# Decoder layer on eight cores: 128 moving columns in the query projection, and a new order of first gates, dot products, selections and the third pair

## What was changed

The order of three tables, the width of the queries' moving operand, one line on DVE and one product on PE:

```diff
-PE_ORDER = (("pair", 0, 1), ("pair", 1, 0), ("pair", 1, 1), ("tiles", 0, 8), ("pair", 2, 0),
-            ("tiles", 8, 12), ("pair", 2, 1), ("tiles", 12, 26), ("pair", 3, 0), ("tiles", 26, 30), ("pair", 3, 1),
-            ("tiles", 30, TILES))
+PE_ORDER = (("pair", 0, 1), ("pair", 1, 0), ("pair", 1, 1), ("tiles", 0, 12), ("pair", 2, 0), ("tiles", 12, 16),
+            ("pair", 2, 1), ("tiles", 16, 26), ("pair", 3, 0), ("tiles", 26, 30), ("pair", 3, 1), ("tiles", 30, TILES))
...
-DVE_ORDER = (("select", 0, 0), ("select", 0, 1), ("select", 1, 0), ("select", 1, 1), ("gates", 0), ("gates", 1),
...
+DVE_ORDER = (("select", 0, 0), ("select", 0, 1), ("select", 1, 0), ("gates", 0), ("backlog", 0, 4), ("select", 1, 1),
+             ("gates", 1), ("backlog", 4, 8), ("select", 2, 0), ("backlog", 8, 12), ("select", 2, 1),
+             ("backlog", 12, 16), ("gates", 2), ("backlog", 16, 18), ("select", 3, 0), ("backlog", 18, 22),
...
-        sb(ctx, "below_h1T", [P, KD, 2 * T])
-        h1T = sb(ctx, "h1T", [P, KD, T])
-        sb(ctx, "beside_h1T", [P, 2, 2, P])
+        h1T = sb(ctx, "h1T", [P, KD, P])
+        sb(ctx, "beside_h1T", [P, 2, KD, T])
...
-                    ins = nc.tensor.transpose(qb[2 + i][:, j * T:(j + 1) * T], h1[0:T, k * P:(k + 1) * P],
-                                              ident[0:T, 0:T])
+                    ins = nc.tensor.transpose(qb[2 + i][:, j * P:(j + 1) * P], h1[:, k * P:(k + 1) * P], ident)
...
-                        ins = mm(side_banks[j][side][:, 0:T], wqs[g][:, k, first:first + P], h1T[:, k, :],
+                        ins = mm(side_banks[j][side][:, 0:P], wqs[g][:, k, first:first + P], h1T[:, k, :],
...
             turn_h1(0)
+            keep_warm(pb[0], 1)
             pe.wait_ge(wq_first_in, 16)
...
-                    ins = run(qryT[:, j, side, :].rearrange("p (a t) -> p a t", a=2),
-                              bank[:, 0:T].unsqueeze(1).to_broadcast([P, 2, T]), ACT.Copy)
+                    ins = run(qryT[:, j, side, :], bank[:, 0:P], ACT.Copy)
...
             mask_scores(1)
+            count_weights(1)
...
             mask_scores(2)
-            count_weights(1)
             mask_scores(3)
```

More of the change, by code:

```diff
@@ new lines @@
+ACT_ORDER = (("pair", 0, 0), ("pair", 0, 1), ("pair", 1, 0), ("gates", 0), ("pair", 1, 1), ("tiles", 0, 4),
+             ("gates", 1), ("tiles", 4, 12), ("pair", 2, 0), ("tiles", 12, 14), ("gates", 2), ("tiles", 14, 16),
+             ("pair", 2, 1), ("tiles", 16, 26), ("pair", 3, 0), ("tiles", 26, 29), ("gates", 3), ("tiles", 29, 30),
+             ("pair", 3, 1), ("tiles", 30, 46), ("gates", 4), ("tiles", 46, TILES))
+DVE_ORDER = (("select", 0, 0), ("select", 0, 1), ("select", 1, 0), ("gates", 0), ("backlog", 0, 4), ("select", 1, 1),
+             ("gates", 1), ("backlog", 4, 8), ("select", 2, 0), ("backlog", 8, 12), ("select", 2, 1),
+             ("backlog", 12, 16), ("gates", 2), ("backlog", 16, 18), ("select", 3, 0), ("backlog", 18, 22),
+             ("select", 3, 1), ("backlog", 22, 30), ("gates", 3), ("tiles", 30, 36), ("select", 4, 0),
+             ("backlog", 36, 40), ("select", 4, 1), ("backlog", 40, 47), ("gates", 4), ("tiles", 47, TILES))
@@ L836, in _ @@
             run(lsd[:, 0:1], lmv[:, 1:2], ACT.Sqrt, bias=eps).then_inc(sd_ready, 1)
-            turned_h1 = [qb[2 + i][:, 0:HALF_K * T].rearrange("p (k t) -> p k t", k=HALF_K) for i in range(2)]
+            turned_h1 = [qb[2 + i][:].rearrange("p (k t) -> p k t", k=HALF_K) for i in range(2)]
             for i in range(2):
```

## The program it belongs to

```python
def _peer(h, w_query, sub_keys, w_down, w_up):
    qry = (xt @ w_query).reshape(T, PEER_HEADS, 2, PEER_KEY_DIM // 2)
    sc = jnp.einsum('thpc,hpkc->thpk', qry, sub_keys)       # 8 heads, 2 sides, 128 keys
    v1, i1 = lax.top_k(sc[:, :, 0], PEER_TOPK)              # top 16 on each side
    v2, i2 = lax.top_k(sc[:, :, 1], PEER_TOPK)
    ...
    best, pos = lax.top_k(cand, PEER_TOPK)                  # 16 of 256 sums
    gate = jax.nn.softmax(best, axis=-1)
    # per token: 8 heads x 16 experts of w_down, w_up (1024 floats each)
    a = gelu(einsum('tkd,td->tk', w_down[idx], x)) * gate
    out = einsum('tk,tkd->td', a, w_up[idx])
```

## Where the time went without the edit

| | us |
|---|---|
| median of the runs shown | 388.74 |
| the runs shown | 388.74, 389.03, 373.95 |
| the profiled execution | 373.95 |
| its span on the slowest core (core 6) | 372.1 |
| spans of the eight cores | 361.0 to 372.1 |

### Profiler output for the unedited kernel

How to read it: one execution, slowest core, us unless ns; L and a number is a source line. 1 busy time by engine, 2 the same in 40 slices (tenths; PEclk the granted TensorE clock), 3 DMA queues, 4 the chain that set the end, 5 groups by cost and what they waited for, 6 DMA issues and landing times.

```text
span 372.1 us, 3496 instructions; the slowest of 8 cores (361.0 to 372.1 us)
## 1 busy us (share of the span) xinstructions
PE 312.9 (84%) x1177; PEld 189.8 (51%) x1177; DVE 230.0 (62%) x569; ACT 102.7 (28%) x211; POOL 70.1 (19%) x73
## 2 busy tenths in 40 slices
PE   8999999969998999995994986978986788656662
PEld 7787998848886859991251441225521222111110
DVE  2569897271579352966939339964269855555465
ACT  4557884531493110014100040002110003000001
POOL 1000000000000000620441315332434425333000
PEclk9999999978999995555897799888999869999998
DMA  8985758600990999599599979999999999999971
GB/s 205 336 287 157 221 151 248 204 0 11 308 321 39 289 329 320 174 302 365 193 304 319 349 277 288 317 326 341 345 339 344 340 338 348 340 311 347 358 284 29
DMA packets 15122, 99.58 MB, mean 268 GB/s; under 512 B 1852, under 2 KB 2108, under 8 KB 4736
## 3 DMA queue, kind: packets, MB, share of 16 engines
q0 software_dynamic: 9360, 67.11, 53.2%
q1 hardware_dynamic: 5744, 32.24, 28.4%
HBM read 99.09 MB, written 0.26 MB: 267 GB/s over the span
## 4 chain that ended last, share of the span: by engine, by line
PE 54%; DVE 17%; DMA 17%; issue 7%; ACT 3%; SPq 0%; POOL 0%; DVEq 0%; POOLq 0%
PE proj L377 18%; DMA tile<-in_experts,eidx 15%; PE small L663 12%; PE proj L610 8%; DVE xd L1191 5%; PE small L610 3%; DMA x_raw<-in_xT 2%; PE small L429 2%; PE small L622 2%; DVE adiag L1199 1%; PE proj L429 1%; PE small L535 1%; DVE lo L910 1%; PE small L462 1%; ACT gel L865 1%
## 5 line engine op out<-in xcount | busy, mean ns | idle before, releaser
L663 PE MATMUL small<-tile,adiag 128*64 128x512 f32 x256 | 131.9, 664 | 43.2 <-DVE adiag L1199 42.8
L1242 POOL DMA_INDIRECT tile<-in_experts,eidx x63 | 66.4, 1054 | 252.8 <-DVE eidx L1124 129.5
L663 PEld LDWEIGHTS small<-tile,adiag 128*64 128x64 f32 x256 | 35.6, 151 | 137.4 <-DVE adiag L1199 75.2
L1191 DVE CUSTOM_DVE_ANT_0 xd<-tile,h 128x1024 f32<-128x1024 f32 x64 | 78.4, 1225 | 29.4 <-DMA tile<-in_experts,eidx 27.7
L865 ACT ACTIVATE gel<-dots 128x1 f32<-128x1 f32 x64 | 12.8, 202 | 128.9 <-DVE dots L1191 128.8
L1199 DVE TENSOR_SCALAR adiag<-cst,gel,gate 128x64 f32<-128x64 f32 x64 | 21.7, 339 | 39.2 <-ACT gel L865 39.0
L910 DVE TENSOR_TENSOR lo<-raw,hi 128x1024 fp32r<-128x1024 f32 x20 | 23.4, 1217 | 8.4 <-ACT hi L702 8.4
L377 PE MATMUL proj<-hi,x_hi 128*128 128x512 f32 x56 | 24.2, 432 | 0.0
L377 PE MATMUL proj<-x_hi,hi 128*128 128x512 f32 (+1 forms) x64 | 23.5, 368 | 0.7 <-DVE lo L901 0.7
L702 ACT ACTIVATE hi<-raw 128x1024 fp32r<-128x1024 f32 x20 | 19.9, 1049 | 12.3 <-DMA raw<-in_w_in 12.3
L377 PE MATMUL proj<-x_hi,lo 128*128 128x512 f32 (+1 forms) x64 | 23.2, 362 | 0.0
(11 more groups left out here) (231 smaller groups left out, 405.9 us busy)
## 6 DMA issues: line engine op xcount, KB each, us to landing
raw<-in_w_in SPq DMA_DIRECT2D x10, 1024.0 KB, 9.6
wo_m<-in_w_out SPq DMA_DIRECT2D x1, 2048.0 KB, 15.5
wo_a<-in_w_out SPq DMA_DIRECT2D x1, 2048.0 KB, 13.7
wq_first<-in_w_query SPq DMA_DIRECT2D x2, 1024.0 KB, 8.9
wq_b<-in_w_query SPq DMA_DIRECT2D x1, 2048.0 KB, 17.0
wq_c<-in_w_query SPq DMA_DIRECT2D x1, 2048.0 KB, 22.1
wq_d<-in_w_query SPq DMA_DIRECT2D x1, 2048.0 KB, 23.9
x_raw<-in_xT SPq DMA_DIRECT2D x3, 512.0 KB, 9.4
```

The lines of the kernel that those rows point to most:

```text
L663: ins = mm(acc_banks[i][0:T, :], adiag[n % DIAGS][:], tile[n % SLOTS][:, 1, i * 512:(i + 1) * 512], start=False, stop=n == TILES - 1)
L1191: v.tensor_tensor_reduce(out=xd[:], in0=tile[n % SLOTS][:, 0, :], in1=h1[:], scale=1.0, scalar=0.0, op0=ALU.mult, op1=ALU.add, accum_out=d ...
L1242: nc.gpsimd.indirect_dma_start(tile[n % SLOTS][:].rearrange("p a d -> p (a d)"), None, experts, bass.IndirectOffsetOnAxis(eidx[:, n // TOP ...
```

## Forecast, written ahead of the run

PE was taken to bind ahead of the first gather, the gathers from there on. Span 372.1 - 6.1 - 2.8 - 4.4 - 3.0 = 355.8 us, time 357.6, forecast 357; its own range 353 to 360, whole range to 373.

## Timing with the edit

The kernel now needs 4.1% less time.

Over 14 executions of each, the changed kernel stands at 0.9588 of the kernel before, with a 95% interval of 0.9543 to 0.9633. Its five comparable executions took 356.9 to 359.5 us, against a forecast of 357. The rows are therefore of core 3.

What follows compares the result with a forecast made beforehand.

Steps and rivals of the forecast that it cites:

- The bound: From the first gather on, gathers bind the kernel; only gaps with idle DMA engines, 11.0 us on core 6, can be won.
- rival 4: All cores share memory, so filled gaps lower the gather rate; slower than before once under 309 GB/s, 8% below; chance 0.08.
- The front part: Ahead of the gathers: earlier `count_weights(1)` removes PE's 3.0 us stall and 3.1 us of clock loss; 6.1 us taken.
- Rival 3: The front returns nothing, as another wait takes the stall's place; 363.7 us, chance 0.05.
- The queries: 128 moving columns at 0.12 us per record, full clock on all cores; 3.9 us earlier on core 6.
- The charge of 0.2 + 0.7 us: Query cost before the first gather: 0.2 us for 40 wider records, 0.7 for wider transposes, copies and protruding part of `keep_warm`.
- The first gap: DMA engines on core 6, 149 to 154 us, 3.6 us empty; 0.8 us stay, 2.8 go.
- The second gap: DMA engines on core 6, 178 to 184 us, 4.4 us empty; early gates and dots close it.
- The 8 us to spare: Ninth gather at about +17 us behind the first, when it was due at +25.
- The third gap: DMA engines on core 6, 220 to 224 us, 3.0 us empty; expected gone through the 8 us lead.
- Rival 2: The third pair stalls elsewhere; if the lead is lost, 3 to 8 us, giving 361 to 366 us; chance 0.10.
- The sum: Slowest core's span: 372.1 - 6.1 - 2.8 - 4.4 - 3.0 = 355.8 us, 357.6 of time.

Runs made afterwards that it cites:

- first group of runs: Changed kernel again, and three variants of its query edits, beside the same runs of the kernel before; the changed kernel again: 0.9632.
- Putting the one line back: Changed kernel with `count_weights(1)` back in its old place, behind the four subtractions and `mask_scores(2)`: 362.9 and 367.2 us.
- first profile: Profile of the changed kernel from its first measurement, before the follow-up runs; ratio to the kernel before 0.9588.
- the three parts: Kernel before plus one part each: earlier `count_weights(1)`, 367.4 to 369.2 us; 128-column queries with added product, 0.9810; new order tables, 0.9784.
- groups 1 and 3: Follow-up sets, four kernels each, on the query edits and on the order; the changed kernel again: 0.9632 and 0.9670 of the kernel before.

## Review

### Why the prediction was right, and where its steps were not

**The bound.** Right. From the first gather on the kernel is bound by its gathers, the gaps were what could be won, and from 160 to 342 us the rate stayed at 333 to 343 GB/s on cores 0 to 5, so rival 4 (the rate falls) did not come. In the first group of runs the rate was 1% lower, far from the 8% at which it would have decided.

**The front part.** Right in mechanism. Putting the one line back costs 4.2 to 5.1 us at the first gather as an average over cores, and 4.4 to 4.7 at the end against the first profile. The sum used 6.1, for core 6, whose front was the slowest of the eight in that one execution; every average on record is smaller. The 5 us for core 3 fit. The clock loss was part of it: a wait of 2.98 us alone does not make 4.2, and behind it, from 81 to 84 us, the clock is 0.60 to 0.66 on all eight cores, where the changed kernel has 1.00 on cores 0 to 5. Rival 3 did not come.

**The queries.** The likeliest case held: 3.74 us per 32 records, 0.06 us more than with 64 columns, so doubling the columns is as good as free where each product brings its own 128x128 weights. The Trainium skill (TensorE: Matmul & The Clock Gate, section Back-to-back issue gap) gives its formula for a matmul alone and says that it counts too little at small widths, where a weight load goes with each matmul. So it does not speak against the forecast, as the prediction had it; by the formula the time would nearly have doubled, and the trace (3.68 and 3.74 us) does not follow it.

Two terms were off. The charge of 0.2 + 0.7 us for wider products, transposes and copies was too high. The 0.2 is counted twice, as the 3.9 us were already worked out with 0.12 us per record. From the first transpose of `h1` to the first gather it takes 11.67 us on cores 0 to 5 now, and took 11.22 to 11.24 on cores 1, 2 and 5 before, so the price is 0.45 us. Of that, 0.42 lies ahead of the first query product, at the transposes and their copy. That is one reason why the first gather came at 138.8 to 140.5 us instead of 141.2; the other is that 141.2 was worked out for core 6, which reached this place latest of the eight. And the reason given for the clock was too large: not all of the edits are needed to hold it. One 512-column product is enough, and so are 128-column transposes.

**The first gap.** Right in kind: 0.8 us were to stay, and on cores 0 to 5 no gap is to be seen. The gap is bound to the slow queries; with the order alone it stayed at 2.2 us.

**The second gap.** This is the step that failed in its reason, while its end, the closed gap, was right. The prediction put 4.4 us down to the early gates and dots, and for the queries I counted the first gap alone. The runs show two covers for one gap. The faster queries close it without the early dots (0.981 where 2.8 us, or 0.992, were expected); the new order, in which the early dots stand, closes it without the faster queries (0.9784). At half clock the early dots were run only together with the later third pair; that they are what closes it there is argued from the tables, since `up(0)` stands ahead of the third pair in either. The 8 us to spare were not there either: at half clock the ninth gather came 25 to 27 us behind the first, when it was due at 25, and at full clock 17 to 22. In the changed kernel, where both are in, taking the early dots out costs nothing that can be measured. The trace of before had said so: the gap was 3.8 us on core 3, whose queries were slow, and core 1, at full clock, had it not. The same window of core 1 before:

```profile
174.00:180.00 6.00, 5.54 (x13) 1.50 (x11) 4.19 (x9) 0.41 (x2) 3.70 (x5) 1.00 1.00 400
```

Nor had cores 2 and 5, the other two at full clock. The prediction used core 1 only as a check of the sum.

**The third gap.** Gone, as forecast, but not by the lead of 8 us that I gave as the reason. With the early dots, and the third pair behind 8 tiles, some 7 us are lost; without them, and the third pair behind 12, none. It is the place of the third pair that counts. The prediction said of it that "the wait itself stays", and that step failed: DVE's wait of 10.2 to 10.5 us fell to 4.0 to 4.4. Rival 2, that the pair stalls elsewhere, did not come at its new place.

**The sum.** Its terms don't describe single edits. Alone, the three parts gave about 5, 7 and 8 us (373.7 - 368.4, 373.7 - 366.7 and 373.7 - 365.4, averages of the times), 21 together before rounding; the whole gave 0.0412 x 374 = 15, and 12 to 14 in groups 1 and 3. The sum came near because I counted each gap once, and each gap can be closed only once. That it met the measured 355.8 us to the tenth is luck: the front was put too high and the charge for the width as well, two reasons for closed gaps were wrong, and in group 1 the slowest core of the same kernel ended at 360.7 us.

### What to carry to other kernels

Count gaps, not edits: where a stream of transfers is the bound, add up the time in which it runs dry, once per gap, and let an edit earn only what no other edit has already filled. When cores of one program differ, compare the fast core's gaps with the slow one's before giving a gap a cause: what is missing on the fast core belongs to what makes the other slow. And an engine that pauses shortly ahead of a long run of small products can lose its clock for all of them; one wide product in the pause was enough here.

### What had not been expected of the hardware

- Whether a core loses the clock behind such a pause changes from core to core and from one execution to the next with the same program: by the mean clocks 26 of 56 cores with 64 columns and no stall, 86 of 144 in the kernel before, and 0 of 120 with one 512-column product in the pause or 128-column transposes ahead of the queries. Once at its lower level, the clock did not come back under 64-column products that kept the engine busy for over 10 us.
- Starting the gathers 5 us earlier on all cores at once cost no bandwidth (333 to 336 GB/s per core before and 335 to 337 on cores 0 to 5 now, between 225 and 335 us), while another group of runs gave 331 to 334 with the same kernel and the same share of 0.99; the ratio was 0.004 higher there.
